# Spatial-gating weights laid out on the host and loaded during attention; router product with its operands exchanged

**Profile.** One profiled execution on the slowest core, in us unless ns is written; L12 is line 12 of the kernel. 1 busy time (PEld: TensorE's weight loads), 2 busy tenths in 40 slices (PEclk: granted clock), 3 DMA queues, 4 the chain that ended last, 5 costly groups with the idle time before them and its releaser, 6 DMA issues. The chain is left out here.

```text
span 3582.0 us, 46492 instructions
## 1 busy us (share of the span) xinstructions
PE 3209.9 (90%) x14500; PEld 2064.1 (58%) x14501; DVE 1600.9 (45%) x4106; ACT 982.4 (27%) x2061; POOL 218.7 (6%) x212
## 2 busy tenths in 40 slices
PE   7898999979999898988999999879899799998995
PEld 5655668857777656864444444366587544444444
DVE  2385456656656355444323323264633433323235
ACT  4274342323233244321111111133532211111110
POOL 0000000000000000000111111100000011111111
PEclk9698999989999999988999999979999799999997
DMA  5201116634544301315999999761031389999985
GB/s 203 72 2 48 42 51 193 203 124 145 186 159 133 125 21 42 118 36 211 412 399 403 402 400 396 309 262 51 17 97 56 150 359 403 409 400 397 393 348 223
DMA packets 287451, 752.36 MB, mean 210 GB/s; under 512 B 25743, under 2 KB 167265, under 8 KB 230984
## 3 DMA queue, kind: packets, MB, share of 16 engines
q1 hardware_dynamic: 234312, 632.62, 46.5%
q0 software_dynamic: 27648, 67.51, 4.8%
q10 hardware_dynamic: 25344, 50.33, 4.2%
HBM read 724.85 MB, written 58.72 MB: 219 GB/s over the span
## 5 line engine op out<-in xcount | busy, mean ns | idle before, releaser
L2739 PE MATMUL up_ps<-experts,x_turned 128*64 128x512 f32 (+1 forms) x2256 | 703.7, 629 | 92.1 <-DMA experts<-in_w_up_dram 72.6
L2739 PEld LDWEIGHTS up_ps<-experts,x_turned 128*64 128x64 f32 (+1 forms) x2256 | 270.1, 162 | 454.2 <-issue 441.2
L289 DVE TENSOR_TENSOR pieces_lo<-weights,pieces_hi 128x512 fp32r<-128x512 f32 (+1 forms) x468 | 316.1, 684 | 459.5 <-ACT pieces_hi L283 458.8
L283 ACT CAST pieces_hi<-weights 128x512 fp32r<-128x512 f32 (+1 forms) x468 | 284.3, 614 | 581.5 <-PE gate_ps L301 163.2
L2763 PE MATMUL y_ps<-experts,hid_turned 128*64 128x512 f32 (+1 forms) x1128 | 345.6, 601 | 1.6 <-ACT hid_turned L2819 1.6
L2886 DVE TENSOR_TENSOR hid_seats<-up_ps,gated 128x256 f32<-128x256 f32 x94 | 57.5, 611 | 578.8 <-ACT gated L2812 578.8
L299 PE MATMUL gate_ps<-h_hi,pieces_hi 128*128 128x512 f32 x624 | 248.9, 399 | 31.9 <-DVE pieces_lo L289 31.9
L2812 ACT ACTIVATE gated<-up_ps 128x256 f32<-128x256 f32 x94 | 36.1, 384 | 773.8 <-PE up_ps L2739 773.8
L301 PE MATMUL gate_ps<-h_hi,pieces_lo 128*128 128x512 f32 x624 | 245.9, 394 | 0.0
L300 PE MATMUL gate_ps<-h_lo,pieces_hi 128*128 128x512 f32 x624 | 245.7, 394 | 0.0
L2763 PEld LDWEIGHTS y_ps<-experts,hid_turned 128*64 128x64 f32 (+1 forms) x1128 | 117.4, 154 | 222.3 <-issue 222.3
(11 more groups left out here) (441 smaller groups left out, 5047.2 us busy)
## 6 DMA issues: line engine op xcount, KB each, us to landing
experts<-in_w_gate_dram SPq DMA_DIRECT2D x141, 1024.0 KB, 7.3
experts<-in_w_up_dram SPq DMA_DIRECT2D x141, 1024.0 KB, 12.0
experts<-in_w_down_dram SPq DMA_DIRECT2D x141, 1024.0 KB, 15.9
ada_weights<-in_w_ada_dram ACTq DMA_DIRECT2D x48, 1024.0 KB, 5.2
rows_sb<-results SPq DMA_DIRECT2D x16, 2048.0 KB, 23.4
weights<-in_w_in_dram SPq DMA_DIRECT2D x57, 512.0 KB, 4.3
weights<-in_w_in_dram SPq DMA_DIRECT2D x12, 2048.0 KB, 11.0
weights<-in_w_out_dram SPq DMA_DIRECT2D x6, 2048.0 KB, 8.1
```

The lines of the kernel that those rows point to most:

```text
L283: act.copy(self.like(view, self.hi[:, i % self.BUFFERS, :, :]), view).then_inc(s["hi_ready"], 1)
L289: dve.tensor_tensor(lo, view, hi.bitcast(F32), ALU.subtract).then_inc(s["lo_ready"], 1)
L2739: made = pe.matmul(up_ps[part, b, :].rearrange("p (h n) -> p h n", h=2), xT[:, b, k, part], experts.up(b + i)[:, :, k, :], start=(k == 0), ...
```

**Starting point.**

| what | value |
|---|---|
| median of 3 runs | 3582.48 us (3579.45 to 3582.55) |
| profiled execution, its own time | 3583.85 us |
| span of the profiled execution | 3582.0 us |
| mean granted TensorE clock | 0.937 of full speed |
| busy share: TensorE, VectorE, ScalarE | 90%, 45%, 27% |

**Reference program.**

```python
def spatial_gating_branch(z, ln_g, ln_b, w_s, b_s):
    z = jax.nn.gelu(z, approximate=False)
    u, v = z[..., :SGU_WIDTH], z[..., SGU_WIDTH:]
    v = layer_norm(v, ln_g, ln_b)
    vc = v.reshape(B, S // SGU_CHUNK, SGU_CHUNK, SGU_GROUPS, SGU_GROUP_DIM)   # chunks of 128 tokens, 8 groups of 64
    sv = jnp.einsum('gij,bnjgd->bnigd', w_s, vc) + b_s.T[:, :, None]
    return u * sv.reshape(B, S, SGU_WIDTH)

def token_mixer(...):
...
    o_a = attention_branch(q, k, v, q_scale, k_scale, cos, sin)
    o_b = spatial_gating_branch(z, sgu_ln_g, sgu_ln_b, w_s, b_s)
    y = jax.nn.sigmoid(gate_a) * (o_a @ w_branch_a) + jax.nn.sigmoid(gate_b) * (o_b @ w_branch_b)
    return y @ w_out

def moe_ffn(h, router_w, router_bias, ...):
    scores = jax.nn.sigmoid((xt @ router_w).astype(jnp.float32))     # 512 tokens x 64 experts
    sel = scores + router_bias
    # 4 of 8 groups, then 8 of 64 experts a token, chosen from sel; weights from scores
...
    return (routed + shared).reshape(B, S, D)
```

**Patch.** The host hands over the gating matrices already turned (`gating_weights`) and the shifts already repeated for every partition (`gating_shifts`). Both are loaded by SyncE in the stage of attention, and the gating stage holds only the mixing products, now in four PSUM banks, and the two VectorE passes. In the router the weight tile (64 columns) is stationary and `hT` (512 tokens) moves, so that the scores come out as experts by tokens; ScalarE copies them to SBUF, TensorE turns them in four transposes after the first two of `turn_h`, and the sigmoid reads the turned scores.

```diff
+def gating_weights(given):
+    return np.ascontiguousarray(given["w_spatial_2"].transpose(0, 3, 1, 2))
+
+def gating_shifts(given):
+    b = np.repeat(given["b_spatial_2"], HD, axis=1)
+    return np.ascontiguousarray(b.reshape(LAYERS, SGU_GROUPS * HD // P, P, P).transpose(0, 2, 1, 3))
...
-def attention(prog, units, oT):
+def attention(prog, units, oT, loads=()):
...
+            if loads:
+                @block.sync
+                def _(sp):
+                    for dst, view in loads:
+                        sp.dma_start(dst, view).then_inc(s["side_loaded"], 16)
+                    sp.wait_ge(s["side_loaded"], 16 * len(loads))
...
-def spatial_gating(prog, l, v, oT):
+def spatial_gating(prog, w_sT, b_wide, v, oT):
...
-            @block.sync
-            def _(sp):
-                sp.dma_start(w_s[:, :, :], d["w_spatial_2"][l].rearrange("g i j -> i g j")).then_inc(s["loaded"], 16)
-                sp.dma_start(b_s[:, :], d["b_spatial_2"][l]).then_inc(s["loaded"], 16)
-                sp.dma_start(pairs[:, :], d["cst_pairs"]).then_inc(s["loaded"], 16)
-
             @block.tensor
             def _(pe):
-                pe.wait_ge(s["loaded"], 48)
-                for j in range(2):
-                    for g in range(4):
-                        last = pe.transpose(turned[:, j, g * P:(g + 1) * P], w_s[:, 4 * j + g, :], prog.ident[:, :])
-                    last.then_inc(s["turned"], 1)
                 for m in range(4):
-                    last = pe.matmul(wide[:, m, :], pairs[:, m * P:(m + 1) * P], b_s[:, :], start=True, stop=True)
-                last.then_inc(s["wide_ready"], 1)
-                for m in range(4):
-                    if m % 2 == 0:
-                        pe.wait_ge(s["w_ready"], m // 2 + 1)
-                    if m >= 2:
-                        pe.wait_ge(s["step"], 2 * (m - 1))
                     for g in (2 * m, 2 * m + 1):
                         ps = half(g)
                         for t in range(TT):
-                            last = pe.matmul(banks[ps, m % 2, t * P:(t + 1) * P], v[:, t, g * HD:(g + 1) * HD],
+                            last = pe.matmul(banks[ps, m, t * P:(t + 1) * P], v[:, t, g * HD:(g + 1) * HD],
                                              w_sT[:, g, :], start=True, stop=True)
                     last.then_inc(s["mixed_ready"], 1)
-            @block.scalar
-            def _(act):
-                for j in range(2):
-                    act.wait_ge(s["turned"], j + 1)
-                    act.copy(w_sT[:, 4 * j:4 * j + 4, :].rearrange("p g i -> p (g i)"), turned[:, j, :]).then_inc(s["w_ready"], 1)
...
-                dve.wait_ge(s["wide_ready"], 1)
-                dve.tensor_copy(b_wide[:, :, :], wide[:, :, :]).then_inc(s["b_ready"], 1)
-                dve.wait_ge(s["b_ready"], 1)
...
-        router_ps = banks[:, 2:2 + TT, 0:EXPERTS]
+        router_ps = banks[0:EXPERTS, 2, :]
+        turned_ps = banks[:, 3, 0:TT * EXPERTS].rearrange("p (t e) -> p t e", t=TT)
+        scoreT = prog.sb(ctx, "score_turned", [EXPERTS, T])
...
                 def score_rows(k):
                     pe.wait_ge(s["h_made"], k + 1)
-                    for t in range(TT):
-                        last = pe.matmul(router_ps[:, t, :], hT[:, k, t * P:(t + 1) * P], rw[:, k, :], start=(k == 0),
-                                         stop=(k == DK - 1))
+                    last = pe.matmul(router_ps, rw[:, k, :], hT[:, k, :], start=(k == 0), stop=(k == DK - 1))
                     if k == DK - 1:
                         last.then_inc(s["made"], 1)
+
+                def turn_scores():
+                    pe.wait_ge(s["made_copied"], 1)
+                    for t in range(TT):
+                        last = pe.transpose(turned_ps[:, t, :], scoreT[:, t * P:(t + 1) * P],
+                                            prog.ident[0:EXPERTS, 0:EXPERTS])
+                    last.then_inc(s["made_turned"], 1)
...
-                for i in range(2 * TT):
+                turn_h(0)
+                turn_h(1)
+                turn_scores()
+                for i in range(2, 2 * TT):
                     turn_h(i)
...
                 act.wait_ge(s["made"], 1)
-                act.activation(score[:, :, :], router_ps, ACT.Sigmoid).then_inc(s["scored"], 1)
+                act.copy(scoreT[:, :], router_ps).then_inc(s["made_copied"], 1)
+                act.wait_ge(s["made_turned"], 1)
+                act.activation(score[:, :, :], turned_ps, ACT.Sigmoid).then_inc(s["scored"], 1)
...
-                    self_attention(prog, qT, kT, v_tok, oT[:, 0, :, :])
-                    spatial_gating(prog, l, v, oT[:, 1, :, :])
+                    w_sT = prog.sb(heads, "w_sT", [P, SGU_GROUPS, P])
+                    b_wide = prog.sb(heads, "b_wide", [P, 4, P])
+                    self_attention(prog, qT, kT, v_tok, oT[:, 0, :, :],
+                                   [(w_sT[:, :, :], d["gating_weights"][l]), (b_wide[:, :, :], d["gating_shifts"][l])])
+                    spatial_gating(prog, w_sT, b_wide, v, oT[:, 1, :, :])
```

More of the change, by code:

```diff
@@ L92, in shape_constants @@
     rope = np.concatenate([np.cos(angle), np.sin(angle), swap], axis=1).astype(np.float32)
-    pairs = (np.arange(8)[:, None] == (np.arange(512) // HD)[None, :]).astype(np.float32)
     index = np.arange(P, dtype=np.float32)[:, None]
@@ L108, in shape_constants @@
         norm[2 * i + side, 2 * n_rows + i * P + np.arange(P)] = 1
-    return {"cst_norm": norm, "cst_lists": lists, "cst_square": square, "cst_buckets": np.concatenate(rows, axis=1), "cst_rope": rope, "cst_pairs": pairs}
+    return {"cst_norm": norm, "cst_lists": lists, "cst_square": square, "cst_buckets": np.concatenate(rows, axis=1), "cst_rope": rope}
 IDENT, BLOCK, WIN, CAUSAL, SEEN, FOXSEL = 0, 128, 256, 384, 896, 897
@@ L795, in attention @@
         with prog.stage("scores_ready", "logits_ready", "probs_ready", "scaled", "turned_ready", "probsT_ready",
-                        "summed_ready", "out_ready", "dve_step") as (block, s):
+                        "summed_ready", "out_ready", "dve_step", "side_loaded") as (block, s):
             pairs = len(units) // 2
             closes = [p for p in range(pairs) if units[2 * p]["closes"]]
+            if loads:
[4 more added lines that the diff above has]
+                    sp.wait_ge(s["side_loaded"], 16 * len(loads))
             @block.tensor
@@ L2149, in _, with self_attention @@
                                              in1=affine[:, 1, :], op0=ALU.mult, op1=ALU.add)
-def self_attention(prog, qT, kT, v_tok, oT):
+def self_attention(prog, qT, kT, v_tok, oT, loads):
     units = []
@@ L2161, in self_attention @@
                                   t == 0, t == TT - 1))
-    attention(prog, units, oT)
-def spatial_gating(prog, l, v, oT):
-    nc, d = prog.nc, prog.dram
+    attention(prog, units, oT, loads)
+def spatial_gating(prog, w_sT, b_wide, v, oT):
     with ExitStack() as ctx:
[L2170 to L2174, removed]
-        work = prog.sb(ctx, "work", [P, 2, T])
[L2176 to L2179, removed]
-            @block.sync
-            def _(sp):
-                sp.dma_start(w_s[:, :, :], d["w_spatial_2"][l].rearrange("g i j -> i g j")).then_inc(s["loaded"], 16)
-                sp.dma_start(b_s[:, :], d["b_spatial_2"][l]).then_inc(s["loaded"], 16)
-                sp.dma_start(pairs[:, :], d["cst_pairs"]).then_inc(s["loaded"], 16)
+        work = prog.sb(ctx, "work", [P, 2, T])
+        banks = prog.ps(ctx, "mixed", [P, 4, T])
+        with prog.stage("mixed_ready", "step") as (block, s):
             @block.tensor
             def _(pe):
-                pe.wait_ge(s["loaded"], 48)
-                for j in range(2):
-                    for g in range(4):
-                        last = pe.transpose(turned[:, j, g * P:(g + 1) * P], w_s[:, 4 * j + g, :], prog.ident[:, :])
-                    last.then_inc(s["turned"], 1)
-                for m in range(4):
-                    last = pe.matmul(wide[:, m, :], pairs[:, m * P:(m + 1) * P], b_s[:, :], start=True, stop=True)
-                last.then_inc(s["wide_ready"], 1)
-                for m in range(4):
-                    if m % 2 == 0:
-                        pe.wait_ge(s["w_ready"], m // 2 + 1)
-                    if m >= 2:
-                        pe.wait_ge(s["step"], 2 * (m - 1))
+                for m in range(4):
                     for g in (2 * m, 2 * m + 1):
@@ L2223, in _ @@
                     link(dve.tensor_tensor(work[:, m % 2, :].rearrange("p (t i) -> p t i", t=TT),
-                                           banks[:, m % 2, :].rearrange("p (t i) -> p t i", t=TT), for_each, ALU.add))
+                                           banks[:, m, :].rearrange("p (t i) -> p t i", t=TT), for_each, ALU.add))
                     link(dve.tensor_tensor(oT[:, m, :], oT[:, m, :], work[:, m % 2, :], ALU.mult))
@@ L2276, in route_tokens @@
```

(4 more changed lines are left out.)

**Effect.** Run time stayed within half a per cent, down by 0.45%.

| | before | after |
|---|---|---|
| median of 11 runs | 3582.48 us (3577.64 to 3588.66) | 3567.31 us (3557.49 to 3574.78) |
| ratio to before | | 0.9955 (95% interval 0.9944 to 0.9965) |
| profiled execution, its own time | 3583.85 us | 3560.06 us |
| its span | 3582.0 us | 3558.2 us |
| mean granted TensorE clock | 0.937 | 0.944 |

The kernel is faster by 0.45%, which is 16.1 us of 3582.5 (12.5 to 20.1 by the interval). The two profiled executions lie 23.8 us apart, more than the medians do. Some of that arose before the change acts: the first score product of attention in layer 0 starts at 1322.0 us in the one and at 1318.6 us in the other. So the traces are read stretch by stretch here, not by their ends.

A forecast was written before the change was run, and what follows sets the result against it. The prediction took the kernel, where the change acts, as a latency-bound serial chain. Gating's 9.8 us a layer (8.3 plus 1.5) made 19.6 us, the router near zero: 3582.5 - 19.6, about 3563 us, range 3555 to 3571.

The forecast's parts named there:

- The gating half of the change: Gating stage of both layers: earlier loads and fewer transposes, products and copies give about 9.8 us a layer, 19.6 us.
- the start of mixing: Gating, each layer: mixing products begin near 1377.5 us instead of 1385.85, 8.3 us sooner, with loads moved under attention.
- The change of stage: Between attention's last copy and the first mixing product: a stage change costs some 0.6 us, by estimate.
- a full clock in the first mixing products: Gating: with TensorE hardly idle before, first mixing products run at full clock instead of half, perhaps 1.5 us a layer.
- The price of a router product: Router loop: one 512-column product replaces four matmuls per step (1.81 us at half clock) and takes perhaps 0.9 us at half.
- ScalarE and VectorE would then bound it: Router loop: with the cheaper product, ScalarE and VectorE bound the loop, which ends some 2 us sooner.
- The loop was to end 2 us sooner: Router loop: expected to end some 2 us sooner with one 512-column matmul per step.
- The strongest fear: Lighter router loop keeps TensorE at half clock into tail and shared expert, delaying selection: some 3592 us; chance of slower 0.02.
- The tail: Behind the router loop: copy of about 0.6 us, then 1.28 us table load or similar transposes, adding about 2 us before selection.
- The router part: Whole router: loop some 2 us sooner, tail about 2 us longer, so it comes out near zero.

**Why the forecast held in sum, and which of its terms were wrong.**

The kernel takes 3567.31 us where 3563 us was forecast, a gain of 16.1 us (12.5 to 20.1) against 19.6 us. The gating half of the change gave 21.1 us by itself, somewhat more than was forecast; what lies between that and 16.1 us is not settled (see the end of this part).

**The main cause.** Gating no longer waits for its own loads and no longer turns them. With only the gating half of the change, and the router as it was, the kernel took 0.9941 of the time before (0.9928 to 0.9955), 21.1 us less. In the traces, the stretch from the start of attention's last copy to the start of the merge stage fell from 19.34 and 19.54 us in the two layers to 8.89 and 8.88 us, together 21.1 us. In the six stretches traced with the old gating it was 19.3 to 20.3 us, in the four with the new one 8.88 to 8.89 us. Nothing runs beside this stretch that could fill it: every engine ends attention before gating begins, and merging begins when gating is done.

**The wait for the loads.** The forecast put the start of mixing 8.3 us sooner in each layer; it moved from 9.66 and 9.94 us behind the start of attention's last copy to 1.01 us in both, 8.65 and 8.93 us sooner. The change of stage, put at 0.6 us, took 0.3 us from the end of that copy to the first product. With only the loads moved, and turning left on the chip, the kernel took 0.9955 (0.9939 to 0.9972), and the traced stretch shrank by 15.0 of the 21.1 us. So by the traces some seven tenths of the gain are the wait and the half clock behind it, two tenths the turning and spreading, and one tenth two smaller things: first products that the clock slowed in one layer, and passes that share two PSUM banks. The Trainium skill, in "DMA: Bandwidth & Descriptors", "Rules for kernel authors", advises to issue a DMA early and wait on its semaphore late, so that its fixed cost overlaps with work; this trace agrees, since TensorE's idle time before its first work in gating went from 5.84 us to 1.09 us.

**The clock.** The forecast gave 1.5 us a layer to a full clock in the first mixing products. That held: VectorE's first sum, which needs the first products, came 2.99 us behind the start of mixing before (1385.85 to 1388.84 us) and comes 1.59 us behind it now, at a granted clock of 0.50 and of 1.00. With the loads alone moved, the transposes ran in 1.06 us in both layers, against 1.97 us behind the idle time. The half clock there was a part of the price of the wait. A short wait alone did not secure the full clock, though: in layer 1 of that kernel it stood at 0.50 from 2566 to 2568 us, in the middle of mixing, and the first sum came 2.59 us behind its start. A term that the forecast left out is small: from the first sum to the merge stage it is 6.3 us instead of 6.7 and 6.6, as the passes no longer wait for products that share two PSUM banks.

**The price of a router product, a step that failed.** The forecast read one 512-column product at about 0.9 us at half clock from two products of attention, which together take 1.13 us at full clock. (Half of 1.13 us, doubled for the half clock, would have been 1.1 us even by that reading.) In the changed trace one takes 1.97 us at the start, at half clock, and 1.07 us at full clock, as much as the four products that it replaced (1.97 or 1.81 us, and 1.0 to 1.1 us). The two products of attention have only 64 rows each, lie on different halves of the array, and start 0.01 us apart. The Trainium skill, in "TensorEngine Tiling (Array Packing)", "Key Properties", says that different tiles can run matmuls in parallel; the trace fits that, since a product over all 128 rows costs as much as such a pair. A fitting row was in the trace before, from the shared expert's product over 128 rows and 512 columns, at full clock:

```profile
1641.67 3.60 PE L2352 MATMUL banks<-hT_e,shared_up 128*128 128x512 f32 x8
```

Eight records, two to a product, in 3.60 us make 0.90 us a product. So the exchange of operands saved TensorE no time in the loop, and the forecast that ScalarE and VectorE would then bound it failed with the price. At full clock each tile takes 1.59 us, 1.00 for the product and 0.59 for the four transposes, and TensorE takes these 0.59 us also where the scaled tile had been ready for 0.24 us. ScalarE and VectorE lie close behind: the later tiles are finished only 0.1 us before their product starts. With the old products a tile that waited for nothing took 1.39 us at full clock (their starts at 1606.61 and 1608.00 us).

**The router's loop and tail.** The loop was to end 2 us sooner. It did, 12.5 us from the first to the last tile instead of 14.6 in layer 0, and 12.6 instead of 16.5 in layer 1, but for another reason: TensorE reached full clock by the second or third tile, where it had reached it at the fifth in layer 0 and at the seventh in layer 1. That the size came out right was luck. The strongest fear, that a lighter loop would keep TensorE at half clock, was thus refuted by the trace. The tail was to cost 2 us: from the last tile's end to the sigmoid's end it takes 3.4 us instead of 1.6. That term was right: the copy takes 0.58 us, and the 1.28 us table load for the sigmoid comes behind it. The Trainium skill, in "ScalarE activation tables: per-element evaluation and per-set limits", "What a function is on this engine", states 1283 ns for such a load, and this trace agrees with its 1.28 us.

**Where the loop's gain went.** Selection and planning follow. The plan names the experts of each pass, and VectorE's conversion of it to integers lets their loads begin; the products behind it stand in TensorE's queue after two products of the shared expert. From the first tile to this conversion it was 47.5 us (layer 0) and 49.4 us (layer 1) before, and 47.4 and 47.5 us after. In all router stages traced it was 47.4 to 47.9 us in the four of the new form and 45.6 to 49.4 us, with a mean of 47.3, in the eight of the old form. The router part is near nothing in the traces, as forecast.

In time, the kernel with only the router half changed measured 1.001 (0.9999 to 1.002), and the whole change 0.9955 where gating alone measured 0.9941. Both differences point to a cost of some 4 us, and both intervals also allow nearly none. No stretch of the traces shows such a cost clear of their spread: from the plan of layer 0 to the first attention copy of layer 1, for one, it was 900.7 and 902.0 us with the new router and 898.4 to 902.0 us with the old one. So whether the router part takes back a few microseconds of gating's 21.1 stays open. That extra loads beside attention do it was tried: loaded without use, they gave 1.0007 (0.9995 to 1.0019), which leaves up to 6.8 us possible and shows none, and attention itself takes 54.2 us in both layers with the loads of the change, as before (54.2 and 54.3 us).

**What to carry to other kernels.**

Where a stage starts with its own loads and nothing else can run in it, as gating did here, it pays the whole wait, and here also half the TensorE clock behind it: load in the stage ahead where the DMA queues are free, and hand over what needs no turning. Price a matmul from a row of the same contraction rows as well as columns; two half-height products in the same time are no price for one of full height. And follow a stage that has become shorter up to the next thing that others wait for, here the plan, before counting it.

**What the runs showed of the hardware.**

Continuous work did not bring the full clock in the old router loop. In its trace TensorE is busy for 5.00 of 5.00 us at a granted clock of 0.50, and in two of the eight old stages the clock stayed at 0.50 for 25 us from the loop's beginning. In all four stages with the 512-column product the clock was full by the third tile. In the old loop weight loads are as busy as the matmuls (5.00 us of PEld beside 5.00 us of PE), in the new one they take 1.84 us beside 5.00 us. What of this the clock follows was not tried.

A late rise was not always a loss. In layer 0 of the kernel with only the loads moved, whose router is the old one, the clock (the third number from the end) rose only behind the router loop, and then stayed full through the shared expert's products:

```profile
1599.00:1604.00 5.00, 5.00 (x25) 4.96 (x25) 0.91 (x2) 2.18 (x3) 0.00 (x0) 0.50 0.00 0
...
1614.00:1619.00 5.00, 5.00 (x23) 3.09 (x23) 4.55 (x14) 0.25 (x1) 0.00 (x0) 1.00 1.02 407
```

Its plan came 45.6 us behind the first tile, against 47.5 us in layer 0 of the kernel before, though its loop was 2 us longer. The half clock that it spent in the loop, layer 0 of the kernel before spent in the counting products and in the beginning of the shared expert's (0.50 and 0.51 from 1619 to 1629 us). It was a loss in another stage: in layer 1 of the kernel before the clock rose late in the loop, fell again to 0.50 from 2820 to 2825 us, and the plan took 49.4 us.
